# Opening rows as four-quarter products, and a regrouped gate chain, in a two-block transformer kernel

### What is the reference?

```python
silu_c  = silu(c);  silu_cc = silu(c_ctx)
mod_l = silu_c  @ mod_w + mod_b          # 6 rows of 1024; rows 0 and 1 are shift and scale
mod_c = silu_cc @ mod_w + mod_b
h_lat = rms_norm(lat, g0) * (1 + mod_l[1]) + mod_l[0]     # 256 tokens
h_ctx = rms_norm(ctx, g0) * (1 + mod_c[1]) + mod_c[0]     # 256 context tokens
q, k, v, r, glr = split(h @ w_in)                         # gated linear attention, 4 heads
g   = log_sigmoid(glr @ w_gate + b_gate) / 16             # two directions, per key feature
b   = cumsum(g)                                           # the decay along the tokens
o   = (q*exp(b)) @ (k*exp(-b))^T (masked) @ v, with the context's state, both directions
y   = (head_rms_norm(o) * silu(r)) @ w_out
```

### Which lines change?

Five things are edited.

1. All eight opening panels are used whole. The activated vectors lie in `cpad`, 32 columns for each k tile of which two are filled and the rest zero. The four k tiles of a half are multiplied on the four column quarters of TensorE at once, each with its own 32 rows of one PSUM bank; a product with `group_sum` then turns a row and adds the four quarters.
2. The order of the opening: the rows come before the norm's sums by one pair more, ScalarE reads rows first, and key panel 0 is split after the rows. The load of `c_wide` and two small loads are issued after the opening.
3. The splits of the weight halves are spread one by one into the gate chain, on ScalarE and VectorE; each scan is cut in two of 1024 elements with a half between them.
4. Each value panel runs ahead of the scores that stood before it; `values(0)` and `values(1)` come after the last panel, and so do ScalarE's squares of the heads.
5. The accumulated modulation panels after the masked scores are grouped 4 and 2 instead of 3 and 3.

```diff
 # TensorE
-                    if a in WHOLE_ROWS:
...
-                    else:
...
+                    pe.wait_ge(S(f"landed{u % RAW}"), 16 * (u // RAW + 1))
+                    for g in range(4):
+                        pe.matmul(PB[32 * g:32 * g + 32, a % TURNS, 0:256], cpad[:, 4 * h + g, :],
+                                  raw[:, u % RAW, g * 256:g * 256 + 256], start=(h == 0), stop=(h == 1))\
+                            .then_inc(S(f"rows{g}"), 1)
...
+                        ins = pe.matmul(o, mod_rows[:, a, rows], group_sum, start=True, stop=True)
...
             row_product(0)
             row_product(1)
-            pe.wait_ge(S("constants"), CONSTANTS)
+            pe.wait_ge(S("group_sum"), 1)
+            turn_rows(0)
+            row_product(2)
+            row_product(3)
             pe.wait_ge(S("squares_folded"), 2)
             for k in range(4):
                 ins = pe.matmul(MB[:, 0, :], ones[:, 0:P], sq1[:, k, :], start=(k == 0), stop=(k == 3))
...
             for i in range(4):
+                token_panel(j, pair, [(0, 0), (0, P), (1, 0), (1, P)])
+                j += 1
                 if i == 0:
                     ctx_scores()
...
+            pe.wait_ge(S("lat_weights"), GH)
+            pe.wait_ge(S("weights_ready"), 2)
+            values(0)
+            values(1)
             values(2)
 # ScalarE
             read_rows(0)
-            read_rows(1)
             act.wait_ge(S("ctx_landed"), 16)
...
                 act.activation(sq1[:, k:k + 4, T:2 * T], xc[:, k:k + 4], ACT.Square).then_inc(S("input_squares"), 1)
-            upper_rows(2)
+            read_rows(1)
+            read_rows(2)
+            read_rows(3)
             act.wait_ge(S("norm_sum"), 1)
             factor(rs[:], MB[:, 0, :], D, 0, "norm_factor")
-            upper_rows(4)
-            read_rows(2)
             h1_upper(0)
...
             read_rows(6)
-            upper_parts(0)
+            read_rows(7)
             h1_upper(2)
-            read_rows(7)
+            upper_half(0)
             h1_upper(3)
...
+            soft(0)
+            soft(1)
+            upper_half(8)
             product(1)
             evacuate_keys(1)
-            upper_parts(3)
+            upper_half(9)
 # VectorE
-            lower_rows(2)
             h1_scale(0)
-            lower_rows(4)
+            h1_scale(1)
             h1_lower(0)
...
             h1_lower(2)
             h1_scale(3)
+            lower_half(0)
             h1_lower(3)
+            lower_half(1)
...
+                if d:
+                    lower_half(9)
                 x4 = x4 if d == 0 else x4[:, ::-1]
-                then(dve.tensor_tensor_scan(x4, resets, x4, 0.0, ALU.mult, ALU.add))
-                lower_half(6 + d)
+                for n in range(2):
+                    v = slice(n * D, n * D + D)
+                    ins = dve.tensor_tensor_scan(x4[:, v], resets[:, v], x4[:, v], 0.0, ALU.mult, ALU.add)
+                    if n == 0:
+                        lower_half(7 + 3 * d)
+                then(ins)
+                lower_half(8 + 3 * d)
...
+            cumulate(0)
+            cumulate(1)
+            lower_half(12)
             dve.wait_ge(S("panel_evacuated"), 4)
+            decay_keys(0)
+            lower_half(14)
+            then(decay_keys(1))
+            lower_half(15)
...
-            accumulate(3)
+            accumulate(4)
```

More of the change, by code:

```diff
@@ L86 @@
 RELEASE = {"S": "parts_ready", "A": "accumulated"}
-WHOLE_ROWS, SPLIT_ROWS = (0, 1, 3, 5), (2, 4, 6, 7)
 SOLVE = ["A", "N2", "N2T", "T2", "N4", "N4T", "T4", "N8", "T8", "T", "U", "W", "T", "U", "W", "T", "U", "W"]
@@ L152, in two_blocks @@
         mod2 = sb("mod2_cols", [P, 48])
-        cact = sb("c_act", [P, 2, 8])
         sc_a = sb("scale_a", [P, 2, 8])
@@ L223, in two_blocks @@
             sq1 = take(KT, 2 * T, at_=e_at + 4096)
-            mod_rows = take(8, 256, at_=GH * T)[0:4]
-            row_sum = ends[0:4, 0:2]
+            mod_rows = take(8, 256, at_=GH * T)
+            cpad = take(KT, 32, at_=0)
+            group_sum = ends[:, 0:2]
             h1 = take(KT, 2 * T, at_=s_at)
@@ L231, in two_blocks @@
             fhi = sb("hidden_hi", [P, FT, T], F32R, scope)
-            cparts = fhi[:, 0, 0:32].rearrange("p (a b) -> p a b", b=4)
             flo = sb("hidden_lo", [P, FT, T], F32R, scope)
@@ L293, in _ @@
                         sp.wait_ge(S(RELEASE[kind]), 2 * i + u % 2 + 1)
-                    elif i in WHOLE_ROWS:
-                        sp.wait_ge(S("rows_whole"), 2 * WHOLE_ROWS.index(i) + u % 2 + 1)
-                    else:
-                        sp.wait_ge(S("rows_lower"), 2 * SPLIT_ROWS.index(i) + u % 2 + 1)
+                    else:
+                        for g in range(4):
+                            sp.wait_ge(S(f"rows{g}"), 2 * i + u % 2 + 1)
                 sp.dma_start(raw[:, u % RAW], panels[u // 2][:, u % 2 * HALF:u % 2 * HALF + HALF])\
@@ L323, in same_block @@
                 keep(v, ALU.is_ge, size - 1, [[size, n], [0, size]], -1)
+            pool.memset(cpad, 0.0).then_inc(S("c_cleared"), 1)
             step(pool.memset(ones[:], 1.0))
@@ L489, in _ @@
             ins.then_inc(S("norm_sum"), 1)
[L490 to L493, removed]
+            turn_rows(1)
             row_product(4)
-            turn_rows(1)
             row_product(5)
+            turn_rows(2)
             row_product(6)
-            turn_rows(2)
             row_product(7)
@@ L944, in _ @@
             act.dma_start(xc, ctx_x).then_inc(S("ctx_landed"), 16)
-            act.dma_start(cwide[:], bass.AP(c_rows.tensor, 0, [[0, P], [1, D]])).then_inc(S("c_landed"), 16)
             act.dma_start(wgl, w_glr).then_inc(S("wgl_landed"), 16)
-            act.dma_start(w_ba[:], w_beta_a).then_inc(S("small_landed"), 16)
-            act.dma_start(hrow, head_rows).then_inc(S("small_landed"), 16)
             done = [0]
@@ L966, in upper_half @@
                         act.wait_ge(S("multiplied"), v_ - PARTS + 1)
-                    else:
-                        act.wait_ge(S("rows_multiplied"), 2 * len(SPLIT_ROWS) - PARTS + v_ + 1)
                     act.activation(whi[:, v_ % PARTS, :], raw[:, u % RAW, :], ACT.Copy)\
@@ L991, in _ @@
             act.wait_ge(S("columns_landed"), 16)
-            act.activation(cact[:].rearrange("p a b -> p (a b)"), cols[:, 0:16], ACT.Silu).then_inc(S("c_ready"), 1)
-            act.wait_ge(S("c_ready"), 1)
-            act.activation(cparts[:, :, 0:2], cact[:].rearrange("p a b -> p b a"), ACT.Copy).then_inc(S("c_upper"), 1)
+            act.wait_ge(S("c_cleared"), 1)
+            act.activation(cpad.rearrange("p k c -> p c k")[:, 0:2, :], cols[:, 0:16].rearrange("p (a b) -> p a b", a=2), ACT.Silu)\
+                .then_inc(S("c_ready"), 1)
             exp_table()
             def read_rows(a):
[L998 to L1011, removed]
+                for g in range(4):
+                    act.wait_ge(S(f"rows{g}"), 2 * a + 2)
+                act.activation(mod_rows[:, a, :], PB[:, a % TURNS, 0:256], ACT.Copy).then_inc(S("rows_read"), 1)
             def h1_upper(q):
@@ L1030, in _ @@
                 act.activation(sq1[:, k:k + 4, T:2 * T], xc[:, k:k + 4], ACT.Square).then_inc(S("input_squares"), 1)
-            upper_rows(2)
+            read_rows(1)
+            read_rows(2)
+            read_rows(3)
             act.wait_ge(S("norm_sum"), 1)
             factor(rs[:], MB[:, 0, :], D, 0, "norm_factor")
-            upper_rows(4)
-            read_rows(2)
             h1_upper(0)
-            read_rows(3)
-            upper_rows(6)
             read_rows(4)
+            read_rows(5)
             h1_upper(1)
-            read_rows(5)
-            upper_rows(7)
             read_rows(6)
-            upper_parts(0)
+            read_rows(7)
             h1_upper(2)
-            read_rows(7)
+            upper_half(0)
             h1_upper(3)
+            act.dma_start(cwide[:], bass.AP(c_rows.tensor, 0, [[0, P], [1, D]])).then_inc(S("c_landed"), 16)
+            act.dma_start(w_ba[:], w_beta_a).then_inc(S("small_landed"), 16)
+            act.dma_start(hrow, head_rows).then_inc(S("small_landed"), 16)
+            upper_half(1)
             upper_parts(1)
@@ L1065, in _, with soft @@
             upper_parts(2)
-            for d in range(2):
+            def soft(d):
                 x4, e4 = (v[:, 4 * d:4 * d + 4, :] for v in (g_x, g_soft))
@@ L1070, in _ @@
                 then(act.activation(e4, e4, ACT.Exp, scale=-1.0))
+                upper_half(6 + d)
                 act.activation(e4, e4, ACT.Ln, bias=eps[:, 2:3]).then_inc(S("gate_soft"), 1)
@@ L1080, in decays, with evacuate_queries @@
                 ins.then_inc(S("gate_exp"), 1)
+            def evacuate_queries(i):
+                act.wait_ge(S("multiplied"), 2 * j + 2)
+                act.activation(g_q[:, 2 * i:2 * i + 2, :], pair(bank()), ACT.Copy).then_inc(S("panel_evacuated"), 1)
+            soft(0)
+            soft(1)
+            upper_half(8)
```

(63 more changed lines are left out.)

### What did one profiled run look like?

One profiled execution on the slowest core, in us unless ns is written; L12 is line 12 of the kernel. 1 busy time (PEld: TensorE's weight loads), 2 busy tenths in 40 slices (PEclk: granted clock), 3 DMA queues, 4 the chain that ended last, 5 costly groups with the idle time before them and its releaser, 6 DMA issues.

```text
span 1057.3 us, 19933 instructions
## 1 busy us (share of the span) xinstructions
PE 980.9 (93%) x8478; PEld 918.5 (87%) x8478; DVE 703.9 (67%) x1098; ACT 551.0 (52%) x830; POOL 27.2 (3%) x70
## 2 busy tenths in 40 slices
PE   5897999979999999699999999989999699999996
PEld 1477999869999999599898999888898699999995
DVE  2669937547777766598865543555668578888743
ACT  2658431555544443565745342656764466666433
POOL 2010000000000000130100000000000000000000
PEclk9898999999999999899999999999999989999999
DMA  9632765536888888247433436444357525555931
GB/s 329 234 121 80 264 234 187 181 127 212 278 275 283 281 274 309 72 149 252 153 120 102 149 113 169 140 160 132 110 201 228 208 99 184 189 188 188 331 100 40
DMA packets 57113, 196.79 MB, mean 186 GB/s; under 512 B 6064, under 2 KB 10560, under 8 KB 56768
## 3 DMA queue, kind: packets, MB, share of 16 engines
q1 hardware_dynamic: 51552, 187.72, 52.3%
q10 hardware_dynamic: 5216, 7.53, 2.6%
q0 software_dynamic: 256, 0.26, 0.1%
HBM read 194.43 MB, written 1.06 MB: 185 GB/s over the span
## 4 chain that ended last, share of the span: by engine, by line
PE 81%; DVE 9%; ACT 5%; DMA 3%; issue 1%; SPq 0%; ACTq 0%; DVEq 0%
PE panel_banks L401 67%; DMA raw<-in_panels 3%; PE work_banks L786 2%; DVE w_lo L1478 2%; PE work_banks L614 2%; ACT w_hi L969 1%; PE work_banks L573 1%; DVE raw L1511 1%; PE work_banks L715 1%; PE panel_banks L454 1%; PE work_banks L757 1%; PE work_banks L546 1%; PE work_banks L869 1%; PE work_banks L488 1%; PE work_banks L814 1%
## 5 line engine op out<-in xcount | busy, mean ns | idle before, releaser
L401 PE MATMUL panel_banks<-act_hi,w_hi 128*128 128x256 f32 (+1 forms) x1600 | 463.3, 290 | 26.3 <-DVE act_lo L1674 11.4
L401 PE MATMUL panel_banks<-act_lo,w_hi 128*128 128x256 f32 (+1 forms) x1600 | 454.5, 284 | 0.0
L401 PE MATMUL panel_banks<-act_hi,w_lo 128*128 128x256 f32 (+1 forms) x1600 | 453.9, 284 | 0.0
L1478 DVE TENSOR_TENSOR w_lo<-raw,w_hi 128x1024 fp32r<-128x1024 f32 x260 | 315.3, 1222 | 163.5 <-ACT w_hi L969 162.8
L969 ACT ACTIVATE w_hi<-raw 128x1024 fp32r<-128x1024 f32 x260 | 272.0, 1054 | 151.4 <-PE panel_banks L401 130.4
L401 PEld LDWEIGHTS panel_banks<-act_hi,w_hi 128*128 128x128 f32 x1600 | 304.6, 190 | 39.5 <-issue 19.5
L401 PEld LDWEIGHTS panel_banks<-act_lo,w_hi 128*128 128x128 f32 x1600 | 304.7, 190 | 1.8 <-issue 0.5
L401 PEld LDWEIGHTS panel_banks<-act_hi,w_lo 128*128 128x128 f32 x1600 | 304.4, 190 | 1.4
L401 PE MATMUL panel_banks<-hidden_hi,w_hi 128*128 128x256 f32 x352 | 98.0, 278 | 2.3 <-ACT hidden_hi L1186 2.3
L401 PE MATMUL panel_banks<-hidden_hi,w_lo 128*128 128x256 f32 x352 | 97.9, 278 | 0.0
L401 PE MATMUL panel_banks<-hidden_lo,w_hi 128*128 128x256 f32 x352 | 97.7, 278 | 0.0
(11 more groups left out here) (269 smaller groups left out, 1032.9 us busy)
## 6 DMA issues: line engine op xcount, KB each, us to landing
raw<-in_panels SPq DMA_DIRECT2D x356, 512.0 KB, 5.0
mix_work<-delta_rows ACTq DMA_DIRECT2D x2, 1024.0 KB, 11.8
x_t<-in_x ACTq DMA_DIRECT2D x1, 1024.0 KB, 9.4
gla_work<-in_ctx_x ACTq DMA_DIRECT2D x1, 1024.0 KB, 14.3
mix_work<-in_rel_bias ACTq DMA_DIRECT2D x1, 1024.0 KB, 10.0
out_x<-ffn_work SPq DMA_DIRECT2D x2, 512.0 KB, 2.6
mix_work<-in_rel_bias ACTq DMA_DIRECT2D x1, 768.0 KB, 14.3
c_wide<-in_c_rows ACTq DMA_DIRECT2D x1, 512.0 KB, 16.6
```

The source lines that it names most:

```text
L401: ins = pe.matmul(out_, a, b, start=start and p == 0, stop=stop and p == 2, skip_group_check=True)
L1478: dve.tensor_tensor(wlo[:, v_ % PARTS, :], raw[:, u % RAW, :], whi[:, v_ % PARTS, :].bitcast(F32), ALU.subtract)\
```

### How long did it take before?

| what | value |
|---|---|
| median of 3 runs | 1060.26 us |
| the profiled execution, its own time | 1059.05 us |
| its span in the trace | 1057.3 us |
| TensorE (PE) busy | 980.9 us, 93% of the span |
| VectorE (DVE) busy | 703.9 us, 67% |
| ScalarE (ACT) busy | 551.0 us, 52% |
| PE's share of the chain that ended last | 81% |
| granted clock of TensorE over the run | 0.973 |
| mean HBM read | 185 GB/s |

### Did it help?

The kernel needs nearly the same time, 0.44% less.

The kernel takes 1059.93 us, the median of 20 runs (1057.67 to 1064.04), where the kernel before takes 1065.48 us (20 runs, 1060.14 to 1068.73). The ratio is 0.9956, 95% interval [0.9942, 0.9971]: 4.7 us faster by the ratio.

The account below looks back on a forecast made before the run. The prediction took TensorE as the limit after the opening and the gate chain; gains of 7 + 8.5 less a charge of 2 made 13.5 us, so 1046.5 us, with 1038 to 1054 in 8 of 10 cases.

Parts of the forecast that it names:

- The opening: Before key panel 0: unsplit row halves keep the queue near 312 GB/s, so panel 0 starts near 44, 10 us earlier.
- the lower clock: In the opening: TensorE is nearly idle, so its clock falls; 3 us taken off for key panel 0, leaving 7.
- The gate chain: Cut scans and an earlier value panel feed TensorE in time, returning 6.1 us idle and most of 2.9 us clock: 8.5.
- The gathered value products and accumulations: Value products gathered at the end put head squares, gates and accumulations closer to the output panel: a charge of 2 us.
- TensorE is the limit afterwards, so the sum carries to the end: After the two stretches: TensorE stays the limit, so the 13.5 us gain holds to the kernel's end.
- The counter-case: Strongest way to come out slower: accumulations awaiting queued panels delay gates some 15 us or more, opening stays slow; about 1066 us.

### Why was the prediction wrong?

The main cause of the measured outcome: the rearrangement wins some 14 us up to the first output panel, near the 13.5 us forecast, and the change gives most of it back over the whole run, because it deletes a 64-byte vector (`c_act`) from the list of allocations. That moves the activation parts (`act_hi`, `act_lo`) against the weight parts (`w_hi`, `w_lo`), and back-to-back three-pass products of 256 columns, some 6,100 pairs, then start 119.9 ns apart in the mean instead of 117.0. With 64 unused bytes in the vector's place, and not one instruction changed, the kernel takes 1048.36 us instead of 1059.93, 11.6 us less: a ratio to the kernel before of 0.9843 instead of 0.9956. The kernel before with the same shift of 64 bytes and its own instructions goes from 1065.61 to 1079.02 us.

Step by step, where the prediction came to 7 + 8.5 - 2 = 13.5 us and 1046.5 us:

- The opening was forecast 10 us earlier, with 3 us lost to the lower clock, a gain of 7. Key panel 0 was to start near 44 and started at 44.54; the granted clock was 0.56 from 40 to 50 us, behind an idle stretch of 6.1 us, and the panel took 13.16 us instead of 11.21, so the clock cost 2.0 and not 3. Its end came 7.5 us earlier, so the size of the gain held. The path was in part another one: the queue delivered at up to 376 GB/s, and the end of the opening hung on ScalarE and VectorE, which modulated and split the last tiles. Nor was TensorE nearly idle throughout: from 20 to 30 us it was busy at the full clock, and the clock was low in the stretches from 30 to 50 us, in which it stood idle before key panel 0.
- The gate chain was forecast to return 8.5 us. From the start of the first half of key panel 1 until the context scores and the first value panel, which stand in the other order after, were both done, the kernel before took 72.5 us (68.80 to 141.32). The kernel after took 65.5 (61.34 to 126.79), with its slower products; with the addresses put back 64.3 (61.95 to 126.22): 8.2 us. This held: of the 6.1 us that TensorE had idled there, 0.3 us of waiting for a split half was left.
- The gathered value products and accumulations were charged 2 us. With the addresses put back, the time from that point to the first output panel was 58.9 us (126.22 to 185.13) against 58.3 (141.32 to 199.66): 0.6 us. The charge was too high by 1.4 us.
- "TensorE is the limit afterwards, so the sum carries to the end": this step failed. It took for granted that a product which the diff doesn't touch keeps its time. From the first output panel to the end the kernel after took 871.9 us; with the addresses put back it took 860.5. That is 11.4 us, and with 1.6 us in the stages ahead it is the whole difference of 13.0 us between the two spans. The kernel before took 857.6 there, 2.9 less than with the addresses put back, in an execution with a granted clock of 0.98 against 0.97 in that part; that rest was not taken apart.
- The counter-case, about 1066 us, named gates held up by 15 us and an opening at the slow clock. The stage with the gates grew by 0.6 us, and the low clock cost the opening 2.0 us; what took the gain back was a third thing that was in the diff, a deleted line of allocation, on which the forecast put no cost.

The likeliest time, 1046.5 us, was counted from a median of 1060.26; the longer series of the kernel before has 1065.48. Against 1065.61 in the same series, the kernel with the addresses put back gained 17.3 us, somewhat more than the 13.5 forecast.

The Trainium skill, on the page "TensorE: Matmul & The Clock Gate", section "Step-by-step: what each phase is for", says: "Loading the next tile's weights doesn't steal SBUF read bandwidth from the running matmul." By that sentence the two reads should not slow each other, wherever the operands lie. The runs here show that the distance between stationary and moving operand does matter: 113.4 to 117.8 ns at one distance, 119.9 at another, with the same instructions, and the measurement decides. That it is these two reads that collide is argued and not shown: 86 products filled 10 us of a stretch at the full clock in which VectorE and ScalarE were idle, and 9.5 us with the addresses put back, but no run took one of the two reads away, and so the mechanism stays open.

### What carries over to other kernels?

A diff that adds or drops a small tensor moves all tensors allocated behind it, and in a kernel with thousands of alike products a few ns for each of them can take back most of what a rearrangement wins: here 64 bytes were worth 1.1%, 11.6 of 17.3 us. Before judging a change, compare the mean time from one product to the next in a stage that the diff doesn't touch; if it moved, put the old addresses back with unused bytes and measure again. Where weight parts and activation parts are read in turn, try a few distances between them; of the three tried here, a distance of 64 bytes modulo 256 was the best.

### What did the hardware show that was not expected?

|---|---|---|---|---|
| 64 | before | 117.0 | 10.89 to 11.31 | 1065.48 |
| 64 | after, 64 bytes unused | 116.9 | 10.90 to 11.31 | 1048.36 |
| 128 | after, 128 bytes unused | 118.7 | 11.38 to 11.40 | 1055.81 |
| 0 | after | 119.9 | 11.51 | 1059.93 |
| 0 | after, both moved by 64 | 119.9 | 11.51 | 1059.53 |
| 0 | before, shifted by 64 | 119.9 | 11.51 | 1079.02 |

At remainder 0 it made no difference which of the two was the stationary operand: the panels with weights and those with activations as the stationary operand both came at 119.9 ns. At remainder 64 the products ran in stretches of two speeds, 113.4 and 117.8 ns; what switches between them stays open.
